# Sums of squares for the head norms: one f32 pass on TensorE, or two passes in the bulk format

### What does this kernel compute?

```python
def rms_norm(x, g):
    xf = x.astype(jnp.float32)
    y = xf * lax.rsqrt(jnp.mean(jnp.square(xf), axis=-1, keepdims=True) + EPS)
    return (y * g.astype(jnp.float32)).astype(x.dtype)
...
def dilated_attention(q, k, v, gq, gk):
    q = rms_norm(q, gq)
    k = rms_norm(k, gk)
...
def _even_mixer(x, norm_g, w_in, qn_a, kn_a, sink_a, qn_b, kn_b, rpb_b, w_out):
    qa, ka, va, qb, kb, vb = _split(h @ w_in, EVEN_SPLITS)
    qa = _rmsnorm(qa.reshape(B, S, A_KV_HEADS, A_GROUP, HEAD_DIM), qn_a)
    ka = _rmsnorm(ka.reshape(B, S, A_KV_HEADS, HEAD_DIM), kn_a)
    qb = _rmsnorm(qb.reshape(B, S, B_HEADS, HEAD_DIM), qn_b)
    kb = _rmsnorm(kb.reshape(B, S, B_HEADS, HEAD_DIM), kn_b)
```

### Which lines change?

ScalarE squares a head unit into the bulk format, ahead of the cast of the weight's high part. VectorE squares the same unit in f32 and subtracts ScalarE's result, which gives the low part. TensorE sums both with two matmuls by a copy of `bones` in the bulk format. The squares lie in the last row of an operand that is free in that stage. In a unit with attention or a shared bank behind a head unit, the sum stands after the 13th bulk matmul instead of the tenth.

```diff
@@ -211,13 +211,14 @@
         tmp = sb("tmp", [P, 2, SEQ])
         ident = sb("ident", [P, P])
         ones = sb("ones", [P, P])
-        bones = sb("bones", [P, P])
+        bones = sb("bones", [P, P], F32R)
         vec = sb("vec", [P, VALL])
         const = sb("const", [P, 4])
         rstd = sb("rstd", [P, SEQ])[:, :]
         nbias = sb("nbias", [P, 16])
         arena = sb("arena", [P, 17000])
         squares = stage[:, 0, :]
+        bones_in = arena[:, 16800:16800 + P]
         psum = ctx.enter_context(nc.psum_tensor("psum", [P, 8, 512], F32))
         MB = psum[:, 7, :]
         eps = const[:, 0:1]
@@ -236,6 +237,7 @@
         norm_sq, norm_sum, norm_total, norm_rstd = sem("norm_sq"), sem("norm_sum"), sem("norm_total"), sem("norm_rstd")
         norm_hi, norm_lo = sem("norm_hi"), sem("norm_lo")
         head_sq, up_hi, gate_abs = sem("head_sq"), sem("up_hi"), sem("gate_abs")
+        head_low, bones_ready = sem("head_low"), sem("bones_ready")
         gate_ln, gate_log, gate_exp = sem("gate_ln"), sem("gate_log"), sem("gate_exp")
         out_done = sem("out_done")
 
@@ -456,6 +458,11 @@
         def normed(n):
             return first_operand if n == 0 else second_operand
 
+        def head_squares(u):
+
+            hi, lo = first_operand if units[u][5][0] in ("a", "b") else second_operand
+            return hi[:, KD - 1, :], lo[:, KD - 1, :]
+
         block = ctx.enter_context(nc.Block())
 
 
@@ -508,9 +515,9 @@
             done(pool.memset(ones[:, :], 1.0))
             done(pool.memset(const[:, 0:1], EPS))
             done(pool.memset(const[:, 1:2], GN_EPS))
-            done(pool.memset(bones[:, :], 0.0))
+            done(pool.memset(bones_in, 0.0))
             for i in range(2):
-                done(pool.memset(bones[64 * i:64 * i + 64, 64 * i:64 * i + 64], 1.0))
+                done(pool.memset(bones_in[64 * i:64 * i + 64, 64 * i:64 * i + 64], 1.0))
             done(pool.memset(ident[:, :], 0.0))
             done(pool.affine_select(out=ident[:, :], in_=ident[:, :], compare_op=ALU.not_equal, fill=1.0, base=0,
                                     pattern=[[-1, P]], channel_multiplier=1))
@@ -619,11 +626,10 @@
 
                 kind, which = units[u][0], units[u][5]
                 s, t = stage[:, u % 2, :], tmp[:, u % 2, :]
-                if u in EVACU and kind != "turn":
+                if u in EVACU and kind not in ("turn", "head"):
                     act.wait_ge(evacuated, EVACU[u] + 1 + more)
                 if kind == "head":
 
-                    nc.scalar.activation(t, s, ACT.Square).then_inc(head_sq, 1)
                     act.wait_ge(head_sum, HEADU[u] + 1)
                     nc.scalar.activation(t, XB, ACT.Ln, bias=eps, scale=1.0 / 64).then_inc(act_step, 1)
                     act.wait_ge(act_step, chain.up())
@@ -645,6 +651,10 @@
                     act.wait_ge(act_step, chain.up())
                     nc.scalar.copy(first_operand[0][:, which, :], t).then_inc(up_hi, 1)
 
+            def square_head(u):
+                act.wait_ge(evacuated, EVACU[u] + 1)
+                nc.scalar.activation(head_squares(u)[0], stage[:, u % 2, :], ACT.Square).then_inc(head_sq, 1)
+
             def gate(u):
 
                 t = tmp[:, u % 2, :]
@@ -820,6 +830,8 @@
                     act.dma_start(near_bias, a["near_bias"].rearrange("p (h k) -> p h k", h=HEADS)).then_inc(rpb_in, 16)
                 last = first(NORMS[ORDER[name] + 1][0]) - KD
                 for u, prev, parts in steps[name]:
+                    if prev is not None and units[prev][0] == "head":
+                        square_head(prev)
                     if u is not None:
                         split_hi(u + 2)
                     if u == steps[name][0][0]:
@@ -954,6 +966,15 @@
                             dve.tensor_tensor(s[:, 0:8, :], g[:, 56:64, :], r[:, 56:64, :], ALU.mult)
                             s, g, r = s[:, 8:64, :], g[:, 0:56, :], r[:, 0:56, :]
                     dve.tensor_tensor(s, g, r, ALU.mult).then_inc(evacuated, 1)
+
+            def square_head(u):
+                s, t = stage[:, u % 2, :], tmp[:, u % 2, :]
+                hi, lo = head_squares(u)
+                dve.wait_ge(evacuated, EVACU[u] + 1)
+                dve.tensor_tensor(t, s, s, ALU.mult).then_inc(dve_step, 1)
+                dve.wait_ge(dve_step, chain.up())
+                dve.wait_ge(head_sq, HEADU[u] + 1)
+                dve.tensor_tensor(lo, t, hi.bitcast(F32), ALU.subtract).then_inc(head_low, 1)
 
             def post(u, f=0):
 
@@ -1344,6 +1365,8 @@
                         dve.wait_ge(norm_rstd, ORDER[name] + 1)
                     if prev is not None:
                         evacuate(prev)
+                        if units[prev][0] == "head":
+                            square_head(prev)
                     soon = any(part[0] == "gla" for part in parts)
                     if soon:
                         gla(*parts[0][1:])
@@ -1417,6 +1440,7 @@
             b0 = VEC["branch_gate_bias"][0]
             dve.tensor_scalar(nbias[:, :], vec[:, b0:b0 + 16], -1.0, None, ALU.mult).then_inc(vec_ready, 1)
 
+            dve.tensor_copy(bones[:, :], bones_in).then_inc(bones_ready, 1)
             q_norms = vec[:, VROWS:VROWS + 6].rearrange("p (a b) -> p a b", b=2)[:, :, 0]
             dve.tensor_scalar(q_norms, q_norms, E ** -0.5, None, ALU.mult).then_inc(dve_step, 1)
             dve.wait_ge(dve_step, chain.up())
@@ -1483,8 +1507,13 @@
                         mm = pe.transpose(XB[:, P * t:P * t + P], src, ident[:, :])
                     mm.then_inc(turned, 1)
                 else:
+                    if HEADU[u] == 0:
+                        pe.wait_ge(bones_ready, 1)
+                    hi, lo = head_squares(u)
                     pe.wait_ge(head_sq, HEADU[u] + 1)
-                    pe.matmul(XB, bones[:, :], tmp[:, u % 2, :], start=True, stop=True).then_inc(head_sum, 1)
+                    pe.matmul(XB, bones[:, :], hi, start=True, stop=False)
+                    pe.wait_ge(head_low, HEADU[u] + 1)
+                    pe.matmul(XB, bones[:, :], lo, start=False, stop=True).then_inc(head_sum, 1)
 
             def ret(h, part):
                 q, k, v = r_q[h % 2], r_k[h % 2], r_v[h % 2]
@@ -1738,7 +1767,7 @@
                     shared = [("shared_bank", prev)] * (prev in shared_before)
                     between = parts + shared if soon else shared + parts
                     n = len(between) + 1
-                    lead = 10 if shared and not soon else 0
+                    lead = 0 if soon or not shared else 13 if units[prev][0] == "head" else 10
                     for i, part in enumerate(between):
                         if u is not None:
                             products(u, mark(i, n, total, lead), mark(i + 1, n, total, lead), *operand)
```

### What does the profiler show before the change?

One profiled execution on the slowest core, in us unless ns is written; L12 is line 12 of the kernel. 1 busy time (PEld: TensorE's weight loads), 2 busy tenths in 40 slices (PEclk: granted clock), 3 DMA queues, 4 the chain that ended last, 5 costly groups with the idle time before them and its releaser, 6 DMA issues.

```text
span 2460.1 us, 31940 instructions
## 1 busy us (share of the span) xinstructions
PE 2408.9 (98%) x12692; PEld 1896.8 (77%) x12692; DVE 1263.8 (51%) x1810; ACT 929.5 (38%) x1447; POOL 113.6 (5%) x179
## 2 busy tenths in 40 slices
PE   8999999999999999998999999999999999999999
PEld 6777777777788888875678888887767776888887
DVE  5445444777653433456665334455655555634433
ACT  5344453436342332435654223342322222522322
POOL 3000000000000000042210000000000000000000
PEclk9999999999999999999999999999999999999999
DMA  4221213222323323331023233222222211333322
GB/s 146 76 69 63 70 54 95 76 62 70 103 86 94 106 91 94 102 95 43 22 79 115 86 96 109 86 88 83 69 69 82 82 51 52 120 95 103 100 87 77
DMA packets 60633, 205.72 MB, mean 84 GB/s; under 512 B 7249, under 2 KB 7249, under 8 KB 60386
## 3 DMA queue, kind: packets, MB, share of 16 engines
q1 hardware_dynamic: 59760, 202.93, 26.9%
q10 hardware_dynamic: 754, 1.14, 0.1%
HBM read 201.94 MB, written 2.10 MB: 83 GB/s over the span
## 4 chain that ended last, share of the span: by engine, by line
PE 85%; DVE 8%; ACT 5%; issue 1%; DMA 0%; POOL 0%; SPq 0%; DVEq 0%; ACTq 0%
PE psum L1458 75%; PE psum L1505 2%; PE psum L1487 1%; PE psum L1498 1%; ACT arena L709 1%; PE psum L1483 1%; DVE wlo L925 1%; DVE stage L956 1%; DVE arena L1152 1%; ACT whi L616 1%; PE psum L1578 1%; DVE cols L1158 1%; PE psum L1584 0%; PE psum L1555 0%; DVE arena L1115 0%
## 5 line engine op out<-in xcount | busy, mean ns | idle before, releaser
L1458 PE MATMUL psum<-hhi,whi 128*128 128x512 f32 x1640 | 652.1, 398 | 21.0 <-DVE wlo L925 9.3
L1458 PE MATMUL psum<-hlo,whi 128*128 128x512 f32 x1640 | 656.8, 400 | 0.0
L1458 PE MATMUL psum<-hhi,wlo 128*128 128x512 f32 x1640 | 645.9, 394 | 0.0
L1458 PE MATMUL psum<-uhi,whi 128*128 128x512 f32 x1392 | 553.6, 398 | 5.7 <-DVE hlo L1001 1.6
L1458 PE MATMUL psum<-ulo,whi 128*128 128x512 f32 x1392 | 551.5, 396 | 0.0
L1458 PE MATMUL psum<-uhi,wlo 128*128 128x512 f32 x1392 | 546.2, 392 | 0.0
L925 DVE TENSOR_TENSOR wlo<-raw,whi 128x1024 fp32r<-128x1024 f32 (+1 forms) x399 | 465.2, 1166 | 61.5 <-ACT whi L616 31.8
L1458 PEld LDWEIGHTS psum<-hhi,whi 128*128 128x128 f32 x1640 | 309.8, 189 | 92.3 <-issue 21.7
L1458 PEld LDWEIGHTS psum<-hhi,wlo 128*128 128x128 f32 x1640 | 309.7, 189 | 70.8 <-issue 6.8
L1458 PEld LDWEIGHTS psum<-hlo,whi 128*128 128x128 f32 x1640 | 310.2, 189 | 69.7 <-issue 8.2
L890 ACT CAST whi<-raw 128x1024 fp32r<-128x1024 f32 x190 | 199.6, 1051 | 352.0 <-PE psum L1458 352.0
(11 more groups left out here) (196 smaller groups left out, 1659.0 us busy)
## 6 DMA issues: line engine op xcount, KB each, us to landing
raw<-in_packed_dram SPq DMA_DIRECT2D x359, 512.0 KB, 3.5
raw<-in_packed_dram SPq DMA_DIRECT2D x40, 256.0 KB, 2.6
x<-in_xt_dram SPq DMA_DIRECT2D x8, 256.0 KB, 8.1
out_dram<-x SPq DMA_DIRECT2D x8, 256.0 KB, 2.0
arena<-in_near_bias_dram ACTq DMA_DIRECT2D x1, 1024.0 KB, 5.4
vec<-in_vec_dram ACTq DMA_DIRECT2D x1, 44.0 KB, 4.3
arena<-in_gla_gate_up_dram ACTq DMA_DIRECT2D x1, 32.0 KB
arena<-in_gla_gate_bias_dram ACTq DMA_DIRECT2D x1, 2.0 KB
```

The costliest lines, as they stand in the source:

```text
L1458: mm = pe.matmul(g, w[:, u % 4, k, :], v[:, k, :], start=n == 0, stop=n == 3 * kt - 1)
```

### How long did it take before?

| what | value |
|---|---|
| time, median of 3 | 2458.71 us (2458.6 to 2459.49) |
| the profiled execution | 2461.83 us, span 2460.1 us |
| TensorE (PE) busy | 2408.9 us, 98% |
| VectorE (DVE) busy | 1263.8 us, 51% |
| ScalarE (ACT) busy | 929.5 us, 38% |
| granted TensorE clock | 0.997 of full speed |
| square of a head unit on ScalarE (L626) | 37 times, median 632 ns |
| f32 sum on TensorE (L1487) | 74 matmul records, two for each of 37 sums, median 591 ns |

### Faster or slower?

Run time stayed within half a per cent, down by 0.26%.

| | before | after |
|---|---|---|
| time, median of 16 runs each | 2460.18 us (2458.6 to 2461.9) | 2453.78 us (2451.7 to 2456.34) |
| ratio, with 95% interval | | 0.9974 (0.9966 to 0.9982) |
| the profiled execution's span | 2460.1 us | 2450.0 us |
| TensorE busy | 2408.9 us | 2394.1 us |
| VectorE busy | 1263.8 us | 1323.4 us |

The change made the kernel 6.4 us faster, where 16 were forecast, and the time lies just above the stated range. The two profiled spans differ by 10.1 us, more than the medians. Part of that is not the change: the profiled execution of before had the granted clock at 0.91, as a mean of 20 us, in two stretches where that of after had 1.00, and each cost it 1.5 us against the same units after. So the medians carry the result, and the traces are compared unit by unit.

A forecast was written before the change was run, and what follows sets the result against it. The prediction took TensorE to bound the kernel, 2408.9 us busy of 2460.1. Its terms, 14.8 + 3 - 3 - 0.2 = 14.6 us saved, gave 2444.1 us, forecast as 2444 us, range 2439 to 2453.

The forecast's parts named there:

- TensorE's own queue sets the time: Stretches with the 37 head units: TensorE hardly pauses, 2408.9 us busy of 2460.1, so what shortens its queue counts in full.
- the f32 sum takes 0.86 us and two bulk passes 0.46: TensorE, per head unit: two bulk matmuls replace the f32 sum, saving 0.40 us each, 14.8 us over 37.
- 3 us come back from the wait for the square: TensorE's idle time for ScalarE's square, 10.1 us in 8 waits: the square ahead of the weight cast returns 3 us.
- the copy of the block matrix costs 0.2 us: Kernel start: copying the block ones into the bulk format adds some 0.2 us.
- VectorE's 51 us mostly fill a gap: VectorE, head units: 2 x 0.69 us added each, mostly within 2.69 us idle waiting for the head's scale.
- the waits made by the change cost 3 us: Mainly the windowed and neighbourhood stage: scale and softmax slip by some 0.3 us, charged 3 us in all.
- The weight's low part had time to spare: VectorE's queue: the weight's low part, split two units ahead, has several us to spare.
- the softmax after the scale: Attention behind the head's scale: scale 0.69 us later by place, 0.40 earlier by shorter sum; softmax slips some 0.3 us.
- the way to slower that was named, 2496 us: VectorE's 1.4 us in series with attention in every head unit: 52 us less 15 saved; chance of slower 0.05.

### Why was the prediction wrong?

The forecast was 2444 us, range 2439 to 2453; measured were 2453.78 us against 2460.18 before, a gain of 6.4 us.

- The main cause of the small gain: the reciprocal of the dilated attention's row sums came late. It stands in VectorE's queue behind the new square, the new subtraction and the weight's low part, and that low part waited in turn for ScalarE's cast, which the change put behind ScalarE's square. It came 2.77 us after the evacuation instead of 1.04, GpSimd scaled the probabilities late, and TensorE's transposes waited for it, 6.6 us between 60 and 300 us of the span where it had been 0.5. The six units concerned, those behind a head unit in which the probabilities of a later block are transposed (13, 15, 22, 24, 31 and 33), should have shrunk by 0.45 us each and grew by 1.07 to 1.47: 10.4 us of the gain were lost there. With nothing changed but the reciprocal's place, ahead of the weight's low part, the kernel took 2444.5 us, 16.3 below before, and those six units went back to their old length: 7.4 of the 10.4 us came back. (1.5 us of that run's gain are in four units in which the change had cost nothing.)
- The other 3.0 us in the six units are a second, smaller cause: TensorE's second pass waited for VectorE's subtraction and started 0.25 to 0.44 us late in each, with the reciprocal moved or not. With VectorE's square and subtraction and the second pass left out, and the reciprocal right behind the evacuation, the six units were 0.60 to 0.67 us shorter than before, and the kernel took 2430.02 us.
- That TensorE's own queue sets the time, so that what is taken from it counts: right. Units behind a head unit in which nothing else waits went from 6.35 to 5.89 us.
- That the f32 sum takes 0.86 us and two bulk passes 0.46: right within 0.05 us. The units show 0.45 us saved instead of 0.40, 16.7 us over 37 units where 14.8 were forecast.
- That 3 us come back from the wait for the square: about right. TensorE's idle time on ScalarE's square fell from 10.1 to 2.9 us. The units that had it, beyond their 0.45 us, are 2.7 us shorter; part of the rest turned into a wait for the low part (3.9 us idle in the second mixer, by the same view of the second pass).
- That the copy of the block matrix costs 0.2 us: the copy took 0.22 us; what it cost the kernel was not measured by itself.
- That VectorE's 51 us mostly fill a gap, and that the waits made by the change cost 3 us: this is the step that failed. The gap read from the trace, 2.69 us before the scale's product, lies behind the weight's low part and behind the reciprocal; the new work was put ahead of both. The weight's low part had time to spare, as the forecast said (it took 2.52 us instead of 1.22 in the run with 2444.5 us and did no harm). The reciprocal behind it had not: GpSimd was done only 0.86 to 1.22 us before TensorE used its result in the six units. And ScalarE's square ahead of its cast was entered as a gain alone, though it delays that low part too. The forecast looked for the harm in the softmax after the scale and did not ask what else stands in the queue between the new work and the gap. Against 3 us charged stand 10.4 us in the six units, 0.4 in three others like them, and 2.1 in the second mixer. The terms close: 16.7 + 2.7 - 10.4 - 0.4 - 2.1 = 6.5 us, and 6.4 were measured.
- What each edit did to the six units: the added VectorE work alone, on the kernel before, lengthened them by 3.3 us (2462.25 us against 2459.23, so 3.0 by the medians). That this equals the charge of 3 us is luck, since the charge was meant mainly for the softmax in the second mixer, and all of it fell in the six units of the first. ScalarE's square ahead of its cast, alone, lengthened them by 4.8 us and gained about as much back elsewhere (2459.97 us); it made the reciprocal as late, 2.78 us after the evacuation, as both edits together. Where the transposes wait for GpSimd, the shorter sum saves nothing, 2.7 us over the six. And the sum's later place makes VectorE evacuate later: with the sum back at the tenth matmul the six units were 2.7 us shorter, though the kernel as a whole, at 2454.21 us, was no faster. Order, unused saving and later place, 4.8 + 2.7 + 2.7, make up 10.2 of the 10.4 us.
- That VectorE's work would be spread in series over all units (the way to slower that was named, 2496 us): not seen. With that work alone on the kernel before, the units other than the six kept their length.
- The 2.1 us in the second mixer: three units (176, 179 and 182) did not shrink by 0.45 us. With one pass only they gained 0.21 of 0.68 us, so more than TensorE's own queue sets their length; that it is attention's chain of work is not shown, as no run isolates it. And each unit behind them grew by 0.23 us. There TensorE's wait for VectorE's evacuation of the values rose (1.6 us in three waits before, 2.3 after), and with the sum back at the tenth matmul it was 1.7 and these units had their old length: this 0.7 us is the later place's.

The Trainium skill, "SBUF — State Buffer", section "Who interferes with whom", says that a VectorE instruction with two SBUF inputs contends with a GpSimd instruction that reads SBUF. This case agrees: the subtraction took 0.69 us alone and 1.83 us beside GpSimd's scaling, and the weight's low part 1.22 us alone and 2.52 beside it.

### What carries over to other kernels?

Before adding work to an engine that is half idle, list what stands behind it in that engine's queue up to the gap that is meant to take it, and for each such instruction who waits for its result and with how much slack; here a reciprocal of 0.16 us, with about 1 us of slack two engines further on, decided over 7 us. Do the same for a change of order on another engine that feeds that queue: ScalarE's new order alone made the reciprocal as late as the whole change did. Put the short instruction that another engine waits for ahead of the long one that nobody needs yet. And when an engine that shares a path with another is started earlier, look at what it will then run beside: with the reciprocal ahead of the square and the subtraction, the kernel kept its loss, 2452.5 us.

### What did the runs show of the hardware?

In the two overlaps told here, of a two-input VectorE instruction on SBUF with GpSimd's multiplication, one or both took longer than alone. A 128x512 subtraction (0.69 us alone) that began 0.62 us after GpSimd's multiplication (1.47 us alone) took 1.83 us and ended 0.55 us after it; GpSimd, which had begun 0.12 us after a VectorE square, took 1.90 us. A 128x1024 subtraction that began with GpSimd's took 2.52 us, its own 1.22 and most of GpSimd's 1.47.
